# Reordering work around a layer norm and in a feed-forward product of a fused two-layer block

**Profile.** How to read it: one execution, slowest core, us unless ns; L and a number is a source line. 1 busy time by engine, 2 the same in 40 slices (tenths; PEclk the granted TensorE clock), 3 DMA queues, 4 the chain that set the end, 5 groups by cost and what they waited for, 6 DMA issues and landing times.

```text
span 1201.8 us, 23243 instructions
## 1 busy us (share of the span) xinstructions
PE 1158.0 (96%) x10112; PEld 1091.6 (91%) x10112; DVE 831.5 (69%) x969; ACT 534.1 (44%) x646; POOL 351.4 (29%) x539
## 2 busy tenths in 40 slices
PE   6999798999998889999999999999999999999998
PEld 6886688999998878999999998898889999999998
DVE  6999976765788498658975433758984576666633
ACT  3351234543332454436454333476588535544431
POOL 7166777998677256100000001000000031000000
PEclk9899899999998999999999999999999999999999
DMA  9999698999996664654554554454244454545541
GB/s 345 393 354 333 202 323 273 306 339 391 364 356 230 241 226 139 234 192 159 214 207 156 195 191 160 141 194 157 71 141 141 142 208 150 201 171 180 205 152 66
DMA packets 114774, 265.75 MB, mean 221 GB/s; under 512 B 7264, under 2 KB 10992, under 8 KB 114544
## 3 DMA queue, kind: packets, MB, share of 16 engines
q1 hardware_dynamic: 83056, 196.21, 46.0%
q10 hardware_dynamic: 25344, 47.07, 11.2%
q0 software_dynamic: 6272, 20.98, 5.4%
HBM read 249.30 MB, written 14.94 MB: 220 GB/s over the span
## 4 chain that ended last, share of the span: by engine, by line
PE 80%; DMA 10%; DVE 5%; SPq 2%; issue 1%; ACT 1%; POOL 0%; ACTq 0%; DVEq 0%
PE bank L2035 80%; DMA ada_slot<-in_ada_w 6%; DMA s_tables<-squares 2%; DVE bank L1424 2%; DMA ring<-in_w_in 1%; DVE bank L1538 1%; DMA squares<-in_ada_w 1%; DVE rstd L1434 1%; SPq L600 1%; SPq L601 1%; DVE h_in L1452 0%; DVE bank L1421 0%; PE bank L2588 0%; DVE ring_split L1476 0%; SPq L640 0%
## 5 line engine op out<-in xcount | busy, mean ns | idle before, releaser
L2035 PE MATMUL bank<-squares_split,ring_split 128*128 128x256 f32 x1056 | 300.5, 285 | 0.0
L2035 PEld LDWEIGHTS bank<-squares_split,ring_split 128*128 128x128 f32 x1056 | 204.5, 194 | 0.0
L2035 PE MATMUL bank<-ada_slot_split,ring_split 128*128 128x256 f32 x432 | 122.3, 283 | 0.0
L1476 DVE TENSOR_TENSOR ring_split<-ring,ada_slot_split 128x2048 fp32r<-128x2048 f32 (+1 forms) x31 | 70.1, 2264 | 53.6 <-ACT ada_slot_split L984 53.6
L2035 PE MATMUL bank<-big_split,ring_split 128*128 128x256 f32 x352 | 99.5, 283 | 0.0
L1424 DVE SCALAR_TENSOR_TENSOR bank<-ada_slot,cact,bank 128x512 f32<-128x512 f32 x114 | 86.1, 755 | 3.7
L2035 PE MATMUL bank<-big_split,ada_slot_split 128*128 128x256 f32 x296 | 84.9, 287 | 0.0
L2035 PEld LDWEIGHTS bank<-ada_slot_split,ring_split 128*128 128x128 f32 x432 | 82.9, 192 | 0.0
L866 POOL TENSOR_TENSOR y_cat<-y_cat,tmp 128x512 f32<-128x512 f32 x8 | 10.7, 1340 | 235.8 <-DVE tmp L1941 235.8
L1476 DVE TENSOR_TENSOR ring_split<-ring,tabw_split 128x2048 fp32r<-128x2048 f32 x22 | 50.4, 2291 | 41.3 <-ACT tabw_split L984 41.3
L984 ACT ACTIVATE ada_slot_split<-ring 128x2048 fp32r<-128x2048 f32 (+1 forms) x31 | 58.2, 1882 | 45.0 <-PE bank L2035 28.9
(11 more groups left out here) (496 smaller groups left out, 3785.5 us busy)
## 6 DMA issues: line engine op xcount, KB each, us to landing
ring<-in_w_fc SPq DMA_DIRECT2D x32, 2048.0 KB, 9.2
ada_slot<-in_ada_w ACTq DMA_DIRECT2D x19, 2048.0 KB, 17.2
ring<-in_w_in SPq DMA_DIRECT2D x18, 2048.0 KB, 8.3
ring<-in_w_ffn_gate SPq DMA_DIRECT2D x5, 2048.0 KB, 7.9
ring<-in_w_ffn_up SPq DMA_DIRECT2D x5, 2048.0 KB, 7.9
ring<-in_w_ffn_down SPq DMA_DIRECT2D x5, 2048.0 KB, 8.4
ring<-in_w_out SPq DMA_DIRECT2D x4, 2048.0 KB, 13.5
ring<-in_w_branch SPq DMA_DIRECT2D x3, 2048.0 KB, 7.8
```

The lines of the kernel that those rows point to most:

```text
L1476: tt(low, whole, high.bitcast(F32), ALU.subtract).then_inc(s("w_low"), 1)
L2035: return pe.matmul(*args, skip_group_check=True, **kw)
```

**Starting point.**

| | before |
|---|---|
| time, median of 3 runs | 1204.83 us (1203.29 to 1208.2) |
| profiled execution's own time | 1203.64 us |
| its span | 1201.8 us |
| TensorE (PE) busy | 1158.0 us, 96% |
| VectorE (DVE) busy | 831.5 us, 69% |
| ScalarE (ACT) busy | 534.1 us, 44% |
| GpSimd (POOL) busy | 351.4 us, 29% |
| chain that ended last | PE 80%, DMA 10%, DVE 5% |

**Reference program.**

```python
mod = (silu(c) @ ada_w[0] + ada_b[0])                 # 6 * 1024 modulation values
h = _rmsnorm(x, norm_g[0, 0]) * (1.0 + scale_m) + shift_m
proj = h @ w_in                                       # a_val, a_gate, q, k, v, g
a = a_val * sigmoid(a_gate)
a = depthwise_conv(a, conv_w)                         # 31 taps, 512 channels
a = silu(_layernorm(a + conv_b, cln_g, cln_b))        # mean and variance over 512
r = silu(g) * _head_rmsnorm(_retention_bidir(q, k, v))
x = x + gate_m * (concatenate([a, r]) @ w_out)
h = _rmsnorm(x, norm_g[0, 1]) * (1.0 + scale_f) + shift_f
x = x + gate_f * (square(relu(h @ w_fc1[0])) @ w_fc2[0])
```

**Change tried.** It changes orders only; the operations and their sizes stay the same. On TensorE, `g1` goes ahead of `mu`, chunk six (`ada6`) behind it, the first lag job behind `var` and the second behind the mean square `ms1`. ScalarE and VectorE follow that order; VectorE does the first retained pair and three slabs of chunk seven ahead of the mean's subtraction, and that chunk's other five slabs behind the layer norm. In FC2, VectorE makes a block's second low part ahead of the chunk's slabs for blocks 4 to 6, where it was between two halves of four.

```diff
-            "ro0", "ro1", "ada5", "rr0", "rr1", "ada6", "mu", "g1", "kl0", "var",
-            "wo0.0", "wo0.1", "ada7", "wo0.2", "ada8", "wo0.3", "kl1", "ada9", "ms1"]
+            "ro0", "ro1", "ada5", "rr0", "rr1", "g1", "mu", "ada6", "var", "kl0",
+            "wo0.0", "wo0.1", "ada7", "wo0.2", "ada8", "wo0.3", "ada9", "ms1", "kl1"]
...
             for j in range(2):
                 root(f"rr{j}", 512)
+            gate_silu(1)
             for j in range(2):
                 act.wait_ge(s("lnxc"), j + 1)
                 act.activation(sq3[:, 2 * j:2 * j + 2, :], conv[:, 2 * j:2 * j + 2, :], ACT.Square).then_inc(s("lnsq"), 1)
-            gate_silu(1)
+            root("var")
             s5_lags_out(0)
-            root("var")
...
             squares(1, False)
-            s5_lags_out(1)
             split_high(2)
             root("ms1")
             shift(1)
+            s5_lags_out(1)
...
             convolve(1, 19, TAPS, resumed=True)
             ada_mod(5)
-            dve.wait_ge(s("conv"), 2 * DVE_TAPS[0] + 2 * DVE_TAPS[1])
-            ada_acc(7)
...
             rms("rr0", 512, "rrs")
+            retained(0)
+            dve.wait_ge(s("conv"), 2 * DVE_TAPS[0] + 2 * DVE_TAPS[1])
+            ada_acc(7, 0, 3)
             job_wait(dve, "mu")
             for j in range(2):
-                dve.wait_ge(s("conv"), 2 * DVE_TAPS[0] + 2 * DVE_TAPS[1])
                 c2 = conv[:, 2 * j:2 * j + 2, :]
                 tt(c2, c2, ps("mu")[:, 0:T].unsqueeze(1).broadcast_to([P, 2, T]), ALU.subtract).then_inc(s("lnxc"), 1)
-            retained(0)
-            ada_mod(6)
             rms("rr1", 512, "rrs")
             retained(1)
             dve.wait_ge(s("rn"), 2)
+            ada_mod(6)
             rms("var", sem="lnrs")
...
+            ada_acc(7, 3)
             ada_acc(8)
...
-                if b < 7:
-                    ada_acc(15 + b, 0, KT if b == 3 else 4)
+                if b == 3:
+                    ada_acc(15 + b)
                 split_low(FC + 2 * (b - FC2) + 1)
                 if 3 < b < 7:
-                    ada_acc(15 + b, 4)
+                    ada_acc(15 + b)
...
-            ada(6)
...
+            project("g1", w_g, 2, h, no_wait)
             begin("mu")
...
-            project("g1", w_g, 2, h, no_wait)
-            s5_lags(0)
+            ada(6)
             begin("var")
...
+            s5_lags(0)
...
             project("wo0.3", w, 2, yt3, no_wait)
-            s5_lags(1)
             ada(9)
             mean_squares(1)
+            s5_lags(1)
```

**Predicted.** TensorE was taken to set the pace nearly everywhere, with gains only where it waits. Gains of 5.7 + 0.3 + 2.9 = 8.9 us, less about 0.9 us for transfers, gave 1196.8 us, range 1191 to 1203.

**Outcome.** Change in run time: -0.81%.

| | before | after |
|---|---|---|
| time, median of 6 runs each | 1205.93 us (1200.96 to 1208.2) | 1195.44 us (1190.81 to 1198.96) |
| ratio, with its 95% interval | | 0.9919 [0.9896, 0.9941] |
| profiled execution, its span | 1203.64 us, 1201.8 us | 1197.92 us, 1196.1 us |
| granted TensorE clock, 128 to 153 us | 0.81 | 0.86 |

The kernel became about 9.8 us faster by the ratio (0.0081 of 1205.93), 10.5 us by the medians. The two profiled executions differ by less, 5.7 us in their spans: the profiled one of after is one of the slower runs of its kernel.

What follows compares the result with a forecast made beforehand.

Steps and rivals of the forecast that it cites:

- the layer-norm part: Around layer norm: reordered jobs shorten TensorE's two waits, 3.23 and 3.98 us; 5.7 us to the projection plus 0.3 us.
- the FC2 part: In FC2: a low part put ahead of four chunk slabs removes most of TensorE's 4.2 us wait; gain 2.9 us.
- The forecast's two pieces: Around layer norm: projection starts 5.7 us earlier; the second lag job leaves the path to the next norm, 0.3 us.
- the mean take 3.5 us behind the gate job: Layer norm, TensorE: the mean takes 3.5 us and ends near 140.0 instead of 137.2.
- one wait of about 1 us ahead of the variance: Layer norm, TensorE: of the two waits, 3.23 and 3.98 us, one of about 1 us is left.
- This chain of VectorE's: Layer norm: VectorE does a 3.35 us reciprocal, one retained pair and three slabs, and subtracts the mean by about 141.6.
- The gate job fills the first wait: Layer norm, TensorE: the second gate job, 7.07 us, moved ahead of the mean, fills the 3.23 us wait, about 129.4 to 136.5.
- the 1.3 us that were forecast for the next low parts: FC2: the chunk's eight slabs delay the next low parts to about 374, some 1.3 us after TensorE could begin them.
- The deduction of 0.9 us for late transfers: FC2: about 0.9 us taken off because transfers feeding the chunks may not come forward by the whole 6 us.
- the strongest rival: FC2: chunk transfers keep their own pace, the low-part wait grows from 4.2 to about 9 us; no separate chance given.

**Why the prediction was right.**

The prediction gave 1196.8 us and a range from 1191 to 1203; the changed kernel took 1195.44 us, and 9.8 us were gained by the ratio of 0.9919 [0.9896, 0.9941]. The main cause is the one it named: TensorE sets the pace and stood waiting for VectorE around layer norm and once in FC2, and the new order shortens those waits. Around layer norm they fell from 7.2 us (3.23 + 3.98) to 3.7 us (3.50 + 0.18), and in FC2 from 5.4 us in the mean of three traces with the old order to 2.8 us in the mean of five with the new one. Each part alone gains: the kernel with only the layer-norm part ran at 0.9965 [0.9937, 0.9992] of the time before, about 4.2 us, and the kernel with only the FC2 part at 0.9973 [0.9953, 0.9992], about 3.3 us.

**The layer-norm part: 6.0 us forecast, 6.0 us in the trace, put together otherwise.** From the heads' mean (the product just ahead of the moved jobs) to the first product of FC1, TensorE took 64.52 us before and 58.53 us after. With the FC2 part undone it took 58.15 us, so that the whole of this is the layer-norm part. The forecast's two pieces were 5.7 us up to the output projection and 0.3 us behind it, for the second lag job. Counted from the heads' mean, the traces have 5.0 us (24.81 to 19.82) and 1.0 us (39.71 to 38.71); that they add up to the same 6.0 us is partly luck. Of the 5.0 us, 3.5 are the shorter waits and 1.6 are the mean's own product, which took 1.89 us in its new place and 3.52 us in its old one; the lag job, 0.4 us longer, and chunk six's job, 0.2 us shorter, make up the rest.

**The sum was right though two terms in it were not.** The prediction let the mean take 3.5 us behind the gate job; it took 1.89 us. It left one wait of about 1 us ahead of the variance; that wait was 3.50 us. The two errors cancel, because the mean is not what the variance waits for: it was done at 139.2, and VectorE subtracted it only at 142.02, after a 3.34 us reciprocal, the first retained pair and three slabs. This chain of VectorE's from the end of the convolution to the end of the subtraction is the term that sets the start of the variance. The forecast had it at about 9.1 us (132.5 to 141.6) and it took 8.3 us (135.00 to 143.30), so the sum held.

**The gate job counts, but the traces do not bear out the reason given.** "The gate job fills the first wait" was told as the source of the gain. With the gate job alone put back behind the mean, it filled the wait ahead of the variance instead, and the projection started 14.65 us behind the end of the convolution, only 1.2 us later than the 13.44 us of the changed kernel (19.82 us before the change). In the times, though, this was the one piece of the layer-norm part whose return showed: 0.9983 [0.9965, 1.0], so that of the 9.8 us about 2.1 us were left. Its trace gives part of a reason, which the prediction did not name: the gate job frees a ring buffer, and FC1's first panel is asked for 8.9 us behind the heads' mean when the job is early and 17.5 us when it is late. In that trace a later chunk's transfer took 15.7 us instead of 8.1 us, VectorE waited 5.08 us for it, and FC1 began 3.15 us later. That the late panel caused the late transfer is not shown, and 3.15 us do not account for the some 7.7 us by which the two ratios differ.

**What shortened the way to the projection** is, in the traces, VectorE's order and the turn of PSUM banks. With VectorE's old order alone (the whole chunk ahead of the subtraction) the projection started 16.92 us behind the convolution; with the lag job alone put back ahead of the variance, 16.11 us, since the variance then took the bank of the second retained pair and waited 6.21 us for VectorE to read it. Each of the three pieces, undone, put FC1's start back by 2.5 to 3.2 us in its trace; they seem to overlap, as their sum of 8.4 us exceeds the 6.0 us of the whole.

**The FC2 part: 2.9 us forecast.** Alone in the kernel before it gave about 3.3 us, as told above, though the trace of that kernel still waited 4.0 us in FC2. In the changed kernel's trace the 4.2 us wait for the low part went, and TensorE waited 1.68 us for a chunk's bias, close to the 1.3 us that were forecast for the next low parts; the bias stands right behind those parts in VectorE's order. The waits also cost clock. In the 10 us behind the wait the granted clock was 0.70 before and 0.84 after (columns: us; busy us of PE, PEld, DVE, ACT, POOL with counts; PEclk; DMA share; GB/s):

```profile
369.50:380.00 10.50, 10.44 (x91) 10.34 (x92) 10.29 (x13) 1.62 (x1) 4.68 (x10) 0.70 0.31 115
```

```profile
369.30:380.00 10.70, 10.66 (x103) 10.48 (x104) 10.45 (x10) 3.41 (x2) 10.10 (x18) 0.84 0.51 188
```

**The deduction of 0.9 us for late transfers was not needed, but the transfers do scatter.** The chunk that block 5 waits for landed 171.9 us behind FC1's first product before and 171.9 us after, and between 170.9 and 174.2 us in eight traces, with no relation to how early FC1 began. So an earlier FC1 brings its transfers with it; the strongest rival, that FC2's chunks keep a pace of their own and swallow the gain, falls. The scatter of some 3 us is as large as each piece. So is that of the stages behind FC2, which the change does not touch: from FC2's first residual to the end the eight traces take 804.8 to 809.7 us. A single piece can therefore be followed in a trace, step by step, and be lost in the times.

**What stays open.** Undoing VectorE's order or the lag job's place lost 2.5 to 2.8 us up to FC1 in their traces, while their times, 0.9919 [0.9893, 0.9945] and 0.9932 [0.9912, 0.9953], can't be told from the whole change; so what these two pieces are worth in time is not shown. Undoing the gate job's place cost more in the times (0.9983) than in its trace. Each trace is a single execution, and the one of the late gate job was the fastest of its kernel's runs. Behind FC2 the traced execution of after also gave back 1.5 us of a lead of 7.2 us, in stages that the change doesn't touch.

**What to carry to other kernels.**

When a job waits, follow its releaser back on the other engine: here VectorE's list between the convolution and the mean's subtraction set the start of the variance. Where jobs take PSUM banks in turn, a job that changes places with its neighbour also changes banks with it, and the neighbour may get another reader to wait for: a 0.65 us job put ahead of the variance made it wait 6.21 us. An early job also frees its weight buffer early and so moves the transfers behind it; look at those when a job is moved. And a piece that can be seen in one trace is not yet one that can be seen in the times.

**What the runs showed of the hardware.**

The same eight products of the mean took 3.52 us behind a wait of 3.23 us in the kernel before, and 1.89 us right behind the gate job in the changed one. The row of before:

```profile
133.67 3.52 PE L2035 MATMUL bank<-big,inv 128*128 128x256 f32 x8
```

In the changed kernel the granted clock was 1.00 over the mean, and 0.50 over the variance, which takes as many products, came behind a wait of 3.50 us and took 3.75 us:

```profile
137.30:139.10 1.80, 1.80 (x11) 1.57 (x10) 1.77 (x2) 0.60 (x1) 1.72 (x5) 1.00 0.28 86
143.50:147.20 3.70, 3.69 (x8) 2.50 (x8) 3.67 (x2) 1.74 (x2) 0.00 (x0) 0.50 0.25 97
```

These are the two levels of the clock, 2.4 and 1.2 GHz. In the run with the gate job late the variance came right behind that job and took 1.89 us. Over the whole stretch around layer norm the granted clock was 0.81 (before) and 0.86 (after):

```profile
128.00:153.00 25.00, 17.79 (x94) 13.99 (x93) 21.16 (x30) 7.08 (x11) 17.95 (x41) 0.81 0.62 215
```

```profile
128.00:153.00 25.00, 21.33 (x119) 17.39 (x120) 24.72 (x39) 11.62 (x16) 14.70 (x32) 0.86 0.66 234
```

The Trainium skill's page "TensorE: Matmul & The Clock Gate" says, under "What's actually happening", that the throttled state is the default and that activity releases it. These rows agree: 0.50 behind the 3.50 us wait, 1.00 behind the gate job. So a job's duration can't be carried to another place in the order without looking at what precedes it.
